# Prompt delta rule: 32x32 diagonal blocks inverted by substitution on VectorE, two doubling levels left to TensorE

### Which function is being tuned?

```python
def gated_delta_rule(q, k, v, g, beta, s0):
    # per chunk; the kernel uses chunks of 128 tokens, 6 heads of 128
    G = jnp.cumsum(gc, axis=-1)
    gamma = jnp.exp(jnp.where(incl, G[..., :, None] - G[..., None, :], -jnp.inf))
    kk = jnp.einsum('nbhik,nbhjk->nbhij', kc, kc)
    a_mat = jnp.where(strict, kk * gamma * bc[..., :, None], 0.0) + jnp.eye(chunk, dtype=F32)
    rhs = jnp.concatenate([vc * bc[..., None], kc * (bc * jnp.exp(G))[..., None]], axis=-1)
    sol = lax.linalg.triangular_solve(a_mat, rhs, left_side=True, lower=True, unit_diagonal=True)
    u, w = sol[..., :DV], sol[..., DV:]
    q_dec = qc * jnp.exp(G)[..., None]
    qk = jnp.einsum('nbhik,nbhjk->nbhij', qc, kc) * gamma
    k_dec = kc * jnp.exp(G[..., -1:] - G)[..., None]
    def step(S, xs):
        q_i, qk_i, u_i, w_i, k_i, d_i = xs
        e = u_i - jnp.einsum('bhck,bhkv->bhcv', w_i, S)
        o = jnp.einsum('bhck,bhkv->bhcv', q_i, S) + jnp.einsum('bhij,bhjv->bhiv', qk_i, e)
        S = S * d_i[..., None, None] + jnp.einsum('bhck,bhcv->bhkv', k_i, e)
        return S, o
# in the mixer: proj = u @ w_in, split into qkv, z, ...; o = rms_norm(o, g_onorm) * silu(z)
```

### What does the change do?

The preparing block now also makes the decay matrices of all four chunks (the cases "ga", "gb" and "at" of the delta block), between pieces of the z projection. SyncE stores the four 32x32 diagonal blocks of each matrix to DRAM and loads them again with one block per partition: 4 chunks x 6 heads x 4 blocks fill 96 partitions. VectorE inverts all 96 blocks at once by substitution, in 30 steps of two instructions, and makes their transposes. Both go to DRAM and come back as diagonal blocks of the 128x128 matrices X4 and XT4, which GpSimd has set to zero, by 32 transfers of 32 partitions x 6 heads x 32 elements, 28 of them issued by SyncE and 4 by ScalarE. The delta block keeps levels 32 and 64 and has a new order of slots. The fill of the expert rows moves to the block before the preparing one, and the product of z with the norm's gains to GpSimd inside the delta block; the z rows are partly copied first and put through Silu later. The diff, cut to its core:

```diff
...
+                sp.dma_start(ys.rearrange("(j s) d -> s j d", s=SLOTS), bc(consts[0:SLOTS, 0:D], 1, NE + OVER)).then_inc(s_ys, 16)
...
-        LV = LEVELS[1:]
+        BS = 32
+        NB = P // BS
+        LV = [BS, 2 * BS]
         NL = len(LV)
-        spare = [ring[k][:, 768 * n:768 * (n + 1)] for k in range(2) for n in range(8)]
-        spare = [v.rearrange("p (h t) -> p h t", h=DN_H) for v in spare]
-        step_of = spare[0:NL]
...
+        A2 = head_tiles(x_flat, 0, 768)
+        step_of = A2
+        NQ = NC_P * DN_H * NB
+        blk, blkT = (x_flat[0:NQ, o:o + BS * BS].rearrange("q (i j) -> q i j", i=BS) for o in (1536, 2560))
+        outer = x_flat[0:NQ, 3584:3840]
+        AT4 = head_tiles(ring[0], *(768 * c for c in range(NC_P)))
+        GT4 = head_tiles(ring[0], *(3072 + 768 * c for c in range(NC_P)))
+        X4 = head_tiles(ring[1], *(768 * c for c in range(NC_P)))
+        XT4 = head_tiles(ring[1], *(3072 + 768 * c for c in range(NC_P)))
+        blk_rows, inv_rows, invT_rows = (nc.dram_tensor(f"{n}_blocks", (NC_P, DN_H, NB, BS, BS), F32, kind="Internal").ap()
+                                         for n in ("decay", "inverse", "inverse_T"))
...
+        def load_inverse(eng, c, dst, src):
+            for b in range(NB):
+                at = slice(BS * b, BS * (b + 1))
+                eng.dma_start(dst[c][at, :, at], src[c, :, b].rearrange("h i j -> i h j")).then_inc(s_xin[c], 16)
...
+                    keep_z(0, ACT.Copy)
+                    for i in range(DN_H):
+                        keep_turned(i, DN_H + i, i % 2)
+                    keep_z(1, ACT.Copy)
...
+                    for c in range(NC_P):
+                        exp(c, 0)
+                        exp(c, 1)
+                        if c >= 1:
+                            keep_at(c - 1, 0)
+                            keep_at(c - 1, 1)
+                        if c == 3:
+                            keep_z(2, ACT.Copy)
+                    keep_at(NC_P - 1, 0)
+                    keep_at(NC_P - 1, 1)
+                    act.wait_ge(s_zk, Z_COPIED)
+                    for p in range(Z_COPIED):
+                        v = zs[:, p // 2, z_cols[p % 2]]
+                        S.activation(v, v, ACT.Silu)
+                    for i in range(DN_H):
+                        keep_turned(DN_H + i, i, 1)
+                        if i % 2 == 1 and i < 5:
+                            keep_z(3 + i // 2, ACT.Silu)
+                    for p in range(5, Z_PARTS):
+                        keep_z(p, ACT.Silu)
+                    act.wait_ge(s_zero, 2)
+                    act.wait_ge(s_out, 32)
+                    load_inverse(act, 0, XT4, invT_rows)
...
+                    masks = bc(const("lower_big"), 1, GH)
+                    def gates(c, g):
+                        hg = slice(GH * g, GH * (g + 1))
+                        y = group(GT4[c], g)
+                        dve.wait_ge(p_fill[g], 2 * c + 1)
+                        V.tensor_tensor(y, bank(2, g), bc(G_[:, c, hg], 2, P), ALU.subtract).then_inc(p_free[g], 1)
+                        dve.wait_ge(p_free[g], 2 * c + 1)
+                        if c >= 2:
+                            dve.wait_ge(p_turn[g], c - 1)
+                            dve.wait_ge(s_blk, 16 * NB * (c - 1))
+                        V.scalar_tensor_tensor(group(A2[c % 2], g), y, 0.0, masks, ALU.max, ALU.add).then_inc(p_G[g], 1)
+                    def matrix(c, g):
+                        A_ = group(A2[c % 2], g)
+                        dve.wait_ge(p_fill[g], 2 * c + 2)
+                        dve.wait_ge(p_exp[g], c + 1)
+                        V.tensor_tensor(A_, A_, bank(2, g), ALU.mult).then_inc(p_free[g], 1)
+                        dve.wait_ge(p_free[g], 2 * c + 2)
+                        V.scalar_tensor_tensor(A_, A_, -1.0, bc(beta[:, c, GH * g:GH * (g + 1)], 2, P), ALU.mult, ALU.mult).then_inc(p_A[g], 1)
+                    for c in range(NC_P):
+                        for g in range(2):
+                            gates(c, g)
+                        for g in range(2):
+                            matrix(c, g)
                     dve.wait_ge(s_a, 7)
                     d(V.tensor_tensor(beG, beta, eG, ALU.mult))
-                    dve.wait_ge(s_zk, Z_PARTS)
-                    zl = zs[0:NS, NC_P, :].rearrange("p (h d) -> p h d", d=P)
-                    d(V.tensor_tensor(zl, zl, bc(g_on[0:NS, :], 1, DN_H), ALU.mult))
+                    for h in range(DN_H):
+                        scale(0, h)
+                    dve.wait_ge(s_in, 16 * NC_P)
+                    for j in range(1, BS - 1):
+                        n = BS - 1 - j
+                        o = outer[:, 0:n * j].rearrange("q (i j) -> q i j", i=n)
+                        d(V.tensor_tensor(o, blk[:, j + 1:BS, j:j + 1].to_broadcast([NQ, n, j]), blk[:, j:j + 1, 0:j].to_broadcast([NQ, n, j]), ALU.mult))
+                        d(V.tensor_tensor(blk[:, j + 1:BS, 0:j], blk[:, j + 1:BS, 0:j], o, ALU.add))
+                    d(V.memset(x_flat[0:NQ, 1536:1536 + BS * BS:BS + 1], 1.0))
+                    V.tensor_copy(blkT, blk.rearrange("q i j -> q j i")).then_inc(s_sol, 1)
...
+                    def gates(c, g):
+                        wait_after(pe, p_free[g], 2 * c)
+                        for i, h in heads_of(g):
+                            ins = TE.matmul(bank(2, g)[:, i, :], bc(g_[:, c, h], 1, P), const("upper"), start=True, stop=True)
+                        ins.then_inc(p_fill[g], 1)
+                    def matrix(c, g):
+                        tk = slice(offset(c), offset(c) + P)
+                        pe.wait_ge(p_free[g], 2 * c + 1)
+                        for i, h in heads_of(g):
+                            ins = TE.matmul(bank(2, g)[:, i, :], qkT[:, DN_H + h, tk], qkT[:, DN_H + h, tk], start=True, stop=True)
+                        ins.then_inc(p_fill[g], 1)
+                    def turn_matrix(c, g):
+                        pe.wait_ge(p_A[g], c + 1)
+                        wait_after(pe, p_keep[g], c)
+                        for i, h in heads_of(g):
+                            ins = TE.transpose(bank(0, g)[:, i, :], A2[c % 2][:, h, :], ident)
+                        ins.then_inc(p_turn[g], 1)
...
+                    some_z(8)
+                    for i in range(DN_H):
+                        turn(i, 1, i, i % 2)
+                        some_z(1)
+                    some_z(2)
...
+                    some_z(2)
+                    pe.wait_ge(s_d, 14)
+                    pe.wait_ge(s_k, DN_H)
+                    for c in range(NC_P):
+                        gates(c, 0)
+                        gates(c, 1)
+                        if c >= 1:
+                            turn_matrix(c - 1, 0)
+                            turn_matrix(c - 1, 1)
+                        some_z(1)
+                        matrix(c, 0)
+                        matrix(c, 1)
+                        some_z(1)
+                    some_z(2)
+                    turn_matrix(NC_P - 1, 0)
+                    turn_matrix(NC_P - 1, 1)
+                    for i in range(DN_H):
+                        turn(DN_H + i, 0, i, 1)
+                        some_z(3)
+                    for _ in z:
+                        pass
+                    pe.wait_ge(s_z, Z_PARTS)
+                    pe.sem_inc(s_zd, 1)
+                @block.sync
+                def _(sp):
+                    sp.wait_ge(s_ys, 16)
+                    for c in range(NC_P):
+                        for g in range(2):
+                            sp.wait_ge(p_A[g], c + 1)
+                        for b in range(NB):
+                            at = slice(BS * b, BS * (b + 1))
+                            sp.dma_start(blk_rows[c, :, b].rearrange("h i j -> i h j"), A2[c % 2][at, :, at]).then_inc(s_blk, 16)
+                        sp.wait_ge(s_blk, 16 * NB * (c + 1))
+                        n = DN_H * NB
+                        sp.dma_start(x_flat[n * c:n * (c + 1), 1536:2560], blk_rows[c].rearrange("h b i j -> (h b) (i j)")).then_inc(s_in, 16)
+                    sp.wait_ge(s_sol, 1)
+                    sp.dma_start(inv_rows.rearrange("c h b i j -> (c h b) (i j)"), x_flat[0:NQ, 1536:2560]).then_inc(s_out, 16)
+                    sp.dma_start(invT_rows.rearrange("c h b i j -> (c h b) (i j)"), x_flat[0:NQ, 2560:3584]).then_inc(s_out, 16)
+                    sp.wait_ge(s_out, 32)
+                    for c in range(NC_P):
+                        sp.wait_ge(s_zero, 2 * (c + 1))
+                        load_inverse(sp, c, X4, inv_rows)
+                        if c > 0:
+                            load_inverse(sp, c, XT4, invT_rows)
                 @block.gpsimd
                 def _(pool):
+                    for g in range(2):
+                        pool.wait_ge(p_turn[g], NC_P)
+                    pool.wait_ge(s_blk, 16 * NB * NC_P)
                     for z in step_of:
```

(154 more changed lines are left out.)

63 lines of the change are left out of this document (12 added, 51 removed).

### What does the profiler show before the change?

The page is one execution under the profiler, slowest core; times in us unless marked ns, Lnnn a source line. Parts: engine busy times, 40 slices in busy tenths (PEclk is TensorE's granted clock), DMA queues, the critical chain, the costliest instruction groups (busy, mean ns, idle before and its releaser), DMA issues. The chain is left out here.

```text
span 1716.3 us, 23070 instructions
## 1 busy us (share of the span) xinstructions
PE 1471.8 (86%) x9107; PEld 999.0 (58%) x9107; DVE 618.2 (36%) x1412; ACT 384.2 (22%) x996; POOL 228.8 (13%) x226
## 2 busy tenths in 40 slices
PE   6999998999896986998883999999977967998880
PEld 3688866999675454554442666666655454554440
DVE  3455533555453032231112543555422041231114
ACT  2144233344223010110011103224323010111011
POOL 0000022011320001222222001001000002222213
PEclk9999998999775997999997999999979988999995
DMA  9311003910433645999994312204352366999975
GB/s 315 109 74 74 1 7 68 210 25 2 157 87 111 273 173 201 381 390 388 399 399 192 130 35 84 100 1 167 141 191 99 127 272 231 379 396 403 397 305 177
DMA packets 97415, 328.99 MB, mean 192 GB/s; under 512 B 19077, under 2 KB 47341, under 8 KB 72431
## 3 DMA queue, kind: packets, MB, share of 16 engines
q1 hardware_dynamic: 81026, 275.42, 43.9%
q0 software_dynamic: 15040, 47.74, 7.8%
q10 hardware_dynamic: 1248, 4.46, 0.6%
HBM read 301.46 MB, written 41.84 MB: 200 GB/s over the span
## 5 line engine op out<-in xcount | busy, mean ns | idle before, releaser
L1962 PE MATMUL pp<-ring,uT 128*64 128x256 f32 x1728 | 230.2, 409 | 36.8 <-issue 27.2
L1962 PEld LDWEIGHTS pp<-ring,uT 128*64 128x64 f32 x1728 | 124.0, 141 | 134.4 <-issue 69.6
L553 PE MATMUL pp<-uT,ring 128*128 128x272 f32 x576 | 136.7, 396 | 0.9 <-PEq L359 0.9
L553 PEld LDWEIGHTS pp<-uT,ring 128*128 128x128 f32 x576 | 109.1, 192 | 22.7 <-issue 1.0
L1644 PE MATMUL pp<-ring,uT 128*128 128x512 f32 x256 | 114.3, 610 | 4.2 <-PEq L135 4.2
L1983 PE MATMUL pp<-ring,uT 128*64 128x512 f32 x432 | 103.2, 599 | 1.2 <-ACT uT L2013 1.2
L2007 ACT ACTIVATE uT<-pp 128x128 f32<-128x128 f32 x64 | 17.7, 277 | 380.0 <-PE pp L1962 380.0
L2001 DVE COPY uT<-pp 128x128 f32<-128x128 f32 x64 | 18.6, 291 | 232.5 <-PE pp L1972 232.5
L2138 POOL DMA_INDIRECT expert_rows<-uT,row_of_slot x64 | 64.7, 1011 | 247.4 <-ACT uT L2013 247.4
L1644 PEld LDWEIGHTS pp<-ring,uT 128*128 128x128 f32 x256 | 49.9, 196 | 67.5 <-issue 67.5
L1950 PE MATMUL pp<-consts 64*128 64x64 f32 x512 | 70.3, 281 | 18.5 <-DMA consts<-normed_rows,token_of_slot 18.5
(11 more groups left out here) (610 smaller groups left out, 2484.1 us busy)
## 6 DMA issues: line engine op xcount, KB each, us to landing
ring<-in_w_exp_gate SPq DMA_DIRECT2D x54, 1024.0 KB, 21.6
ring<-in_w_exp_up SPq DMA_DIRECT2D x54, 1024.0 KB, 27.3
ring<-in_w_exp_down SPq DMA_DIRECT2D x54, 1024.0 KB, 27.5
expert_rows<-consts SPq DMA_DIRECT2D x1, 12544.0 KB, 64.4
ring<-in_w_in_a SPq DMA_DIRECT2D x4, 3072.0 KB, 11.7
scaled_rows<-in_w_exp_gate SPq DMA_DIRECT2D x10, 1024.0 KB, 23.9
scaled_rows<-in_w_exp_up SPq DMA_DIRECT2D x10, 1024.0 KB, 30.6
scaled_rows<-in_w_exp_down SPq DMA_DIRECT2D x10, 512.0 KB, 21.6
```

Of the source, the lines that this page charges most:

```text
L553: TE.matmul(pp[n % 2][:, at], w[:, j, ct * P:(ct + 1) * P], uT[:, j, t], start=(j == 0), stop=(j == DJ - 1))
L1962: ins = TE.matmul(pp[0][q * SLOTS:(q + 1) * SLOTS, b * 512:b * 512 + 2 * P], xT[b][:, j, :], w[:, :, j, q, :], start=(j == 0), stop=(j == ...
```

### How long did it take before?

| | us |
|---|---|
| median of 3 runs | 1712.77 |
| span of the profiled execution | 1716.3 |
| TensorE busy in it | 1471.8 (86%) |
| VectorE busy | 618.2 (36%) |
| ScalarE busy | 384.2 (22%) |
| GpSimd busy | 228.8 (13%) |

### What was expected?

TensorE was taken to set the delta block's pace, and a new serial chain the preparing block's end. The sum was 1712.8 - 80 + 29 + 4 = 1666 us, range 1638 to 1695 us.

### What happened to the run time?

The kernel now needs 3.3% less time.

The changed kernel took 1656.8 us, the median of 4 runs (1655.3 to 1658.18), against 1715.39 us for the kernel before (4 runs, 1709.75 to 1721.72: the three above and a fourth). The ratio is 0.9665, with a 95% interval of 0.9629 to 0.97: 3.35% faster, or 57.5 us. The profiled execution spans 1655.9 us.

A forecast was written before the change was run, and what follows sets the result against it.

The forecast's parts named there:

- 80 us less in the delta block: Delta block: expected to take 84 us instead of 164 us, because most of TensorE's work there goes.
- 29 us more in the preparing block: Preparing block: expected to take 90 us against 61, its end set by a new serial chain.
- 4 us for a lower clock: Start of the delta block: TensorE idles before it, so a lower clock there was to add 4 us.
- four levels are worth 68 us: Delta block: four of six levels go, 576 matmul records counted from the code, or 68 us of TensorE's work.
- the gates, key products and transposes take 14 us with them: Delta block: these 120 records leave, 14 us of TensorE's work, which the preparing block gets.
- the delta block takes 84 us after the change: Delta block: 72 us of remaining work, plus starts, the last chunk's end and thinner overlap between two lanes, 84 us.
- the preparing block takes 90 us, by the serial chain through the substitution: Preparing block: last matrix at 45 us, store and reload 7, substitution 21, inverse store 3, issuing 11, barrier 3: 90 us.
- SyncE's 28 issues hold the block's end: End of the preparing block: SyncE issues 28 transfers at 0.4 us each, 11 us, before the block can end.
- The strongest way to be slower: Transfers of 128-byte rows cost 1.5 us each and recurrence keeps the delta block at 130 us: 1735 us; slower, chance 0.04.
- the fill has room where it goes: Fill of the expert rows, moved ahead of the preparing block: it has room there; no time was added for it.

### Why was the prediction right, and where its terms missed?

The cause of the gain is that TensorE bounded the delta block and lost more than half of its work there. The block went from 158.6 to 74.5 us, with TensorE busy 151.25 us before and 69.89 us after, in 1272 and 576 matmul records. When the products of the two levels that are left were issued twice in the changed kernel, 240 records more, the block grew by 26.4 us, 0.110 us for each: TensorE paces it after the change. For the kernel before, its 7.4 us of idle time in the block and the 47.4 us that went with four levels alone say the same, though less sharply. The preparing block gave back 28.6 us. The two blocks together make -55.5 us, and the measured difference was 57.5 us, by a ratio of 0.9665 (0.9629 to 0.97). The prediction was 1666 us from 1712.8, a gain of 46.8 us, made of 80 us less in the delta block, 29 us more in the preparing block and 4 us for a lower clock; the measured 1656.8 us lies in its range, 1638 to 1695 us. Between the two traces the gain is 60.4 us, 13.4 more than forecast: 4.1 of them lie in the delta block, 0.4 in the preparing block, 4 in the term for the clock, and 5.8 in a stretch that the change does not touch, less 0.9 us in the rest.

**That four levels are worth 68 us: the mechanism held, the size did not.** With levels 2 to 16 left out of the kernel before and nothing else changed, the delta block fell from 158.6 to 111.2 us, by 47.4 us, and the kernel took 1667.5 us (ratio 0.9736). TensorE's busy time fell by 58.6 us, but its idle time in the block rose from 7.4 to 18.6 us, as the levels had hidden turns through VectorE that the old order of slots now exposed. Here the count of records times their pace, 68 us, promised 21 us more than the cut alone brought.

**That the gates, key products and transposes take 14 us with them: too small.** 120 records at 0.112 us are 13.4 us of work. But going from the shortened old block to the changed one (111.2 to 74.5 us) saved 36.7 us: moving these products out and the new order of slots also removed their waits. TensorE was idle 18.6 us there and is idle 4.6 us now. The runs do not separate the move from the new order. The forecast had 82 us for the levels and these products together, and the block lost 84.1: one part was 21 us too large and the other 23 us too small, and the forecast gave no reason why they should cancel, so that the sum came near is luck.

**That the delta block takes 84 us after the change: 9.5 us too long.** The forecast had 72 us of TensorE's work and 12 us for starts, the end of the last chunk and a thinner overlap of the lanes. The work took 69.9 us; the 72 us came from a stretch that holds 42 records of its neighbours (1314 against the block's 1272). The 12 us were the larger miss. Of the 9.5 us, 5.4 cancel in the difference, as the old block was put at 164 us by the same stretch and takes 158.6: the term of -80 us measured -84.1. The stretch of the kernel after has 4.6 us of idle time in it. The two lanes overlap almost without a gap, as the time line after the change shows (start us, duration us):

```profile
330.20 0.83 PE L1247 MATMUL pp<-ring,x 128*128 128x128 f32 x6
330.87 0.83 PE L1255 MATMUL pp<-qkT 128*128 128x128 f32 x6
331.54 0.83 PE L1267 MATMUL pp<-state,qkT 128*128 128x128 f32 x6
332.21 0.83 PE L1245 MATMUL pp<-x,ring 128*128 128x128 f32 x6
332.88 0.83 PE L1247 MATMUL pp<-ring,x 128*128 128x128 f32 x6
```

Each group of six starts 0.67 us behind the one ahead of it, whether it is of a level or of the recurrence: that is a pace of 0.112 us for each record.

**That the preparing block takes 90 us, by the serial chain through the substitution: near in size (87.6 us), wrong in one link.** By the first products the block grew from 59.0 to 87.6 us, 28.6 us where 29 was forecast. The last matrix was ready 39.4 us behind the first z product, or 43.7 us by the forecast's start of the block 4.3 us ahead of it, where 45 was forecast; its blocks were stored and back 5 us later (7 forecast), and the substitution with its transposed copy took 23.6 us (21 forecast). All this is hidden beside the gate projection: without the 60 instructions of the substitution the delta block started at 315.23 us, against 315.00 us with them, and the kernel took 1658.5 us. What ends the block is TensorE's own work (z and the moved products, to 299.5 us, 72.1 us into the block where 56.1 us did before), then 1.7 us until the first loads, and then the issuing. The chain through the substitution was only just shorter: its second store, issued at 295.97 us, landed 3.9 us later, at 299.9 us, 1.3 us before the first loads. Two chains of nearly equal length met there; the forecast named the wrong one, and that its size came out right is luck.

```profile
L866 DVE TENSOR_TENSOR x<-x 96x30 f32<-96x30 f32 (+14 forms) x30 | 10.4, 348 | 1.0
L867 DVE TENSOR_TENSOR x<-x 96x30 f32<-96x30 f32 (+14 forms) x30 | 9.8, 328 | 1.0
```

These are the substitution's groups in the kernel after (count, busy us, mean ns, idle before): 20.2 us, and taking all of it away moved nothing. The slack is the 1.3 us named, so a longer substitution would soon be seen.

**That SyncE's 28 issues hold the block's end: right.** They took 13.4 us (11 forecast). With the 32 loads issued by SyncE and ScalarE, 16 each, the issuing took 7.8 us, the delta block started 5.6 us earlier and the kernel took 1651.1 us. The Trainium skill, "DMA: Bandwidth & Descriptors", section "Issuing engines are not separate DMA queues", says that issuing from several engines at once saves only the issuing sequencer's time, usually small beside the transfer. The trace agrees with the first half; here that time is not small, as 28 issues of 0.47 us stand in a row, and a transfer lands 1.9 us after its issue. The strongest way to be slower, 1.5 us for each of the small transfers and a delta block held at 130 us by the recurrence, did not come. Its 1735 us does not follow from its terms either: 46 us more for the block and 1.1 us more for each of the 28 issues would give 1743 us.

**That a lower clock at the start of the delta block adds 4 us: the slow start came, but it was no addition.** The granted clock was 0.55 in the 13.8 us of idle time ahead and 0.50, the lower of the two levels, in the first 5 us of work; the first six records took 1.62 us, where six take 0.83 us at full clock. But the kernel before started slowly as well. The first 14.7 us of the delta block, kernel before first (us, busy time and records of TensorE first, the granted clock third from the end):

```profile
285.30:300.00 14.70, 11.09 (x55) 9.55 (x56) 11.78 (x21) 4.13 (x7) 5.38 (x6) 0.65 0.90 191
```

```profile
315.00:329.70 14.70, 13.96 (x92) 13.66 (x93) 8.27 (x17) 5.91 (x11) 5.06 (x6) 0.73 0.02 3
```

The clock was 0.65 before and 0.73 after, and the new block did more in this time, 92 records against 55. The term made the forecast 4 us too slow.

**That the fill has room where it goes: right, and it had room where it was.** Put back into the delta block, it left the block at 74.6 us and the kernel at 1657.7 us.

### What carries over to other kernels?

Where one engine paces a stage, the records taken from it times their pace in that stretch are a first estimate of the gain; how much of it arrives depends on what the work had hidden, so cut the work and rebuild the order of the slots together (47 us by cutting the levels alone, 84 us with the other products moved and a new order as well). Work given to an idle engine is free only up to the next thing that ends last: here 20 us of VectorE cost nothing, with 1.3 us to spare, and a row of 28 small transfers at the end of a block took 13 us with TensorE waiting. Share such a row between issuing engines (5.6 us here), and judge it in the trace by the start of the next block.

### What was not expected of the hardware?

The block for the samples and the gate block, the same 566 matmul records, took 115.7 us in one trace of the kernel before, 107.9 us in a second trace of it, and 109.9 us after the change. The granted clock over this stretch was 0.67, 0.74 and 0.71. In both traces of the kernel before the clock fell to its lower level (1.2 GHz) 52 us into the stretch, while TensorE was busy without a gap, as it had been for 40 us, the last 27 of them at full clock (2.4 GHz; 0.98 granted from 468.0 to 496.2 us in the first trace). What differs between them comes after the fall: in the first trace the clock stayed at the lower level for 48 us, in the second it was back at full after 7 us. After the change it fell only 60 us into the stretch, after 34 us at full clock. Ten us from 50 to 60 us behind the first product of the samples (the granted clock stands third from the end), the first trace of the kernel before and then the trace after the change:

```profile
493.90:503.90 10.00, 10.00 (x47) 7.67 (x48) 5.50 (x11) 1.77 (x8) 1.89 (x1) 0.60 0.18 53
```

```profile
439.50:449.50 10.00, 10.00 (x73) 8.09 (x74) 6.20 (x14) 3.32 (x12) 1.89 (x1) 0.99 0.18 55
```

TensorE is busy all of both and does 47 records in the one and 73 in the other. The next ten us in the two traces of the kernel before, 60 to 70 us behind the first product:

```profile
503.90:513.90 10.00, 10.00 (x39) 7.76 (x38) 2.70 (x6) 1.15 (x4) 0.00 (x0) 0.50 0.18 52
```

```profile
505.50:515.50 10.00, 9.12 (x67) 7.18 (x64) 7.08 (x14) 3.92 (x14) 0.00 (x0) 1.00 0.18 52
```

What makes the clock fall under steady work, and what sets the moment of its return, these runs do not settle. The Trainium skill, "TensorE: Matmul & The Clock Gate", section "What's actually happening", says of the clock's rise that its moment varies from run to run, so that one kernel shows different numbers of slow matmuls. The two traces of the kernel before agree: the rise behind the fall came after 7 us in one and after 48 us in the other. A difference of 8 us in a stretch that a change does not touch is thus no effect of the change until a second trace shows it.
